# Sparse attention of a decoder trunk: the order of its units, and where the second tile's probabilities are summed

**Profile.** How to read it: one execution, slowest core, us unless ns; L and a number is a source line. 1 busy time by engine, 2 the same in 40 slices (tenths; PEclk the granted TensorE clock), 3 DMA queues, 4 the chain that set the end, 5 groups by cost and what they waited for, 6 DMA issues and landing times.

```text
span 1496.3 us, 21184 instructions
## 1 busy us (share of the span) xinstructions
PE 1478.5 (99%) x7435; PEld 1220.1 (82%) x7437; DVE 1223.5 (82%) x1336; ACT 1077.8 (72%) x1357; POOL 88.0 (6%) x107
## 2 busy tenths in 40 slices
PE   9999999999999999999999999999999999999997
PEld 7888888888867788888888888888888888888885
DVE  5666655556576699999999999999999999999997
ACT  5666644446456588788888888888888888888886
POOL 6000000000033000100000000000000000000101
PEclk9999999999999999999999999999999999999999
DMA  9740466585432479999999999999999999999970
GB/s 344 282 141 29 170 206 205 177 336 177 167 113 85 151 265 411 345 411 403 379 365 401 374 366 391 385 370 384 392 373 377 390 368 367 401 376 373 409 313 29
DMA packets 204843, 448.98 MB, mean 300 GB/s; under 512 B 6730, under 2 KB 39604, under 8 KB 204724
## 3 DMA queue, kind: packets, MB, share of 16 engines
q1 hardware_dynamic: 200832, 432.19, 78.0%
q0 software_dynamic: 3664, 15.74, 2.8%
q10 hardware_dynamic: 292, 0.31, 0.1%
HBM read 442.45 MB, written 9.97 MB: 302 GB/s over the span
## 4 chain that ended last, share of the span: by engine, by line
PE 96%; DVE 2%; ACT 1%; issue 0%; POOLq 0%; DVEq 0%; ACTq 0%
PE ps L1624 20%; PE ps L1619 20%; PE ps L1621 20%; PE ps L838 8%; PE ps L841 8%; PE ps L846 8%; PE ps L1649 2%; PE ps L953 2%; PE ps L982 1%; PE ps L1035 1%; PE ps L808 1%; PE ps L1438 1%; PE ps L1349 1%; PE ps L1600 0%; PE ps L915 0%
## 5 line engine op out<-in xcount | busy, mean ns | idle before, releaser
L2963 DVE TENSOR_TENSOR w_lo<-ring,w_hi 128x1024 fp32r<-128x1024 f32 x672 | 810.8, 1223 | 55.4 <-ACT w_hi L2190 19.0
L2190 ACT ACTIVATE w_hi<-ring 128x1024 fp32r<-128x1024 f32 x672 | 711.5, 1061 | 170.5 <-PE ps L1624 170.2
L1619 PE MATMUL ps<-w_hi,x_hi 128*128 128x512 f32 x896 | 354.7, 396 | 0.0
L1621 PE MATMUL ps<-w_hi,x_lo 128*128 128x512 f32 x896 | 349.7, 390 | 0.0
L1624 PE MATMUL ps<-w_lo,x_hi 128*128 128x512 f32 x896 | 276.5, 390 | 0.4 <-DVE w_lo L2963 0.4
L2300 DVE TENSOR_TENSOR f_w_lo<-ring,f_w_hi 128x1024 fp32r<-128x1024 f32 (+1 forms) x139 | 169.0, 1223 | 113.0 <-ACT f_w_hi L1755 112.5
L1755 ACT ACTIVATE f_w_hi<-ring 128x1024 fp32r<-128x1024 f32 (+1 forms) x139 | 145.4, 1054 | 114.8 <-PE ps L846 114.3
L1624 PEld LDWEIGHTS ps<-w_lo,x_hi 128*128 128x128 f32 x896 | 168.1, 188 | 36.7 <-DVE w_lo L2963 0.8
L1619 PEld LDWEIGHTS ps<-w_hi,x_hi 128*128 128x128 f32 x896 | 168.3, 188 | 33.5
L1621 PEld LDWEIGHTS ps<-w_hi,x_lo 128*128 128x128 f32 x896 | 168.6, 188 | 33.1
L1619 PE MATMUL ps<-w_hi,a_hi 128*128 128x512 f32 x440 | 172.0, 391 | 0.0
(11 more groups left out here) (354 smaller groups left out, 1264.7 us busy)
## 6 DMA issues: line engine op xcount, KB each, us to landing
ring<-in_moe_w_gate SPq DMA_DIRECT2D x56, 2048.0 KB, 10.4
ring<-in_moe_w_up SPq DMA_DIRECT2D x56, 2048.0 KB, 10.4
ring<-in_moe_w_down SPq DMA_DIRECT2D x56, 2048.0 KB, 10.1
ring<-in_ffn_w_gate SPq DMA_DIRECT2D x11, 1024.0 KB, 5.2
ring<-in_ffn_w_up SPq DMA_DIRECT2D x11, 1024.0 KB, 7.4
ring<-in_ffn_w_down SPq DMA_DIRECT2D x11, 1024.0 KB, 5.0
ring<-in_w_in_ab SPq DMA_DIRECT2D x4, 2048.0 KB, 12.6
ring<-in_w_in_c SPq DMA_DIRECT2D x4, 2048.0 KB, 13.1
```

What stands on the lines that cost most here:

```text
L1619: pe.matmul(ps[:, bnk, :], hi, w_h, start=first_ and (bnk != part.open), stop=False, skip_group_check=True)
L1621: pe.matmul(ps[:, bnk, :], lo, w_h, start=False, stop=False, skip_group_check=True)
L2190: sc_.activation(w_hi[:, high_e.k % STAGES, :], raw(slot, q), ACT.Copy).then_inc(hi_ready, 1)
L2963: ve.tensor_tensor(w_lo[:, st, :], raw(slot, q), w_hi[:, st, :].bitcast(F32), ALU.subtract).then_inc(lo_ready, 1)
```

**Timings so far.**

| | before |
|---|---|
| median of 3 runs | 1497.88 us (1497.54 to 1497.9) |
| profiled execution | 1497.81 us, its span 1496.3 us |
| PE busy | 1478.5 us (99%), granted clock 0.998 |
| DVE busy | 1223.5 us (82%) |
| ACT busy | 1077.8 us (72%) |
| POOL busy | 88.0 us (6%) |
| chain that ended last | PE 96%, DVE 2%, ACT 1% |
| NSA's rounds in the span | about 411 to 476 us |

**Task.**

```python
q, kc, vc, ks, vs, kw, vw, gl = jnp.split(h @ w_in, ...)   # 16 heads, 4 kv groups of 64
gates = sigmoid(gl.reshape(B, S, 16, 3))
o_cmp = masked_softmax(q . compress(kc)) @ compress(vc)    # compressed branch, 15 blocks
o_sel = masked_softmax(rot(q) . rot(ks), causal) @ vs      # selected branch
o_win = masked_softmax(rot(q) . rot(kw), causal) @ vw      # window branch
y = gates[..., 0:1] * o_cmp + gates[..., 1:2] * o_sel + gates[..., 2:3] * o_win
```

**Modification.** Three lists of steps are put in another order, on TensorE, ScalarE and VectorE. On ScalarE the exponentials of both tiles of a unit now stand together, with the copy of block 2 of unit `r-2` ahead of them and that of block 0 of unit `r-1` behind them. On TensorE the turn of block 0 of the next unit comes after both weighted sums instead of between them, and three steps of the compressed branch move by a place or two. On VectorE the steps of the compressed branch and some `weigh` and `nsa_block` change places. Besides, the exponentials of tile 1 no longer have `accum_out`, and `weigh` sums the probabilities of both tiles by `tensor_reduce`.

```diff
@@ TensorE
             nsa_scores(1, 1)
+            nsa_turn_q(2)
             hidden_turn()
-            nsa_turn_q(2)
...
             nsa_scores(3, 1)
+            cmp_scores()
             nsa_weighted(1, 0)
-            nsa_probs_turn(2, 0)
-            cmp_scores()
             nsa_weighted(1, 1)
             cmp_back()
+            nsa_probs_turn(2, 0)
...
             nsa_weighted(2, 0)
+            nsa_weighted(2, 1)
             nsa_probs_turn(3, 0)
-            nsa_weighted(2, 1)
...
             nsa_scores(5, 1)
+            cmp_turn()
             nsa_weighted(3, 0)
-            cmp_turn()
             nsa_weighted(3, 1)
...
             nsa_weighted(4, 0)
+            nsa_weighted(4, 1)
             nsa_probs_turn(5, 0)
-            nsa_weighted(4, 1)
...
             nsa_weighted(5, 0)
+            nsa_weighted(5, 1)
             nsa_probs_turn(6, 0)
-            nsa_weighted(5, 1)
             cmp_weighted(2)
@@ ScalarE
             def nsa_exps(a, tt):
-                exps(4 + a, nsa_probs[a % 2], True, tts=[tt], into=sums[:, a % 2, :] if tt else None)
+                exps(4 + a, nsa_probs[a % 2], True, tts=[tt], into=None)
...
             mlp_tanh()
+            nsa_block(0, 0)
             nsa_exps(1, 0)
-            nsa_block(0, 0)
             nsa_q(2)
             nsa_exps(1, 1)
 
+            nsa_block(0, 2)
             nsa_exps(2, 0)
-            nsa_block(0, 2)
+            nsa_exps(2, 1)
             nsa_block(1, 0)
-            nsa_exps(2, 1)
-
+
+            nsa_block(1, 2)
             nsa_exps(3, 0)
-            nsa_block(1, 2)
+            nsa_exps(3, 1)
             nsa_block(2, 0)
-            nsa_exps(3, 1)
-
+
+            nsa_block(2, 2)
             nsa_exps(4, 0)
-            nsa_block(2, 2)
-            nsa_block(3, 0)
             cmp_exps()
             nsa_exps(4, 1)
-
+            nsa_block(3, 0)
...
@@ VectorE
                 ve.wait_ge(probs_ready, 2 * (4 + a) + tt + 1)
-                if tt == 0:
-                    step(ve.tensor_reduce(total, prob_of(nsa_probs[a % 2], True, 0), AX, ALU.add))
+                step(ve.tensor_reduce(total, prob_of(nsa_probs[a % 2], True, tt), AX, ALU.add))
                 step(ve.reciprocal(total, total))
...
             nsa_top(2, 1)
+            weigh(2, 0)
             compressed()
-            weigh(2, 0)
...
             cmp_add()
+            cmp_shift()
 
             nsa_top(4, 0)
+            nsa_block(2)
             weigh(3, 1)
-            nsa_block(2)
-            cmp_shift()
             nsa_top(4, 1)
+            weigh(4, 0)
             cmp_weigh()
 
             nsa_top(5, 0)
-            weigh(4, 0)
+            nsa_block(3)
             weigh(4, 1)
-            nsa_block(3)
             nsa_top(5, 1)
```

More of the change, by code:

```diff
@@ L2113, in _ @@
             mlp_tanh()
+            nsa_block(0, 0)
             nsa_exps(1, 0)
-            nsa_block(0, 0)
             nsa_q(2)
             nsa_exps(1, 1)
+            nsa_block(0, 2)
             nsa_exps(2, 0)
-            nsa_block(0, 2)
+            nsa_exps(2, 1)
             nsa_block(1, 0)
-            nsa_exps(2, 1)
+            nsa_block(1, 2)
             nsa_exps(3, 0)
-            nsa_block(1, 2)
+            nsa_exps(3, 1)
             nsa_block(2, 0)
-            nsa_exps(3, 1)
+            nsa_block(2, 2)
             nsa_exps(4, 0)
-            nsa_block(2, 2)
-            nsa_block(3, 0)
             cmp_exps()
             nsa_exps(4, 1)
+            nsa_block(3, 0)
+            nsa_block(3, 2)
             nsa_exps(5, 0)
-            nsa_block(3, 2)
             cmp_block()
@@ L2141, in _ @@
             nsa_y_high(1)
+            nsa_block(4, 2)
             nsa_exps(6, 0)
-            nsa_block(4, 2)
+            nsa_exps(6, 1)
             nsa_block(5, 0)
-            nsa_exps(6, 1)
+            nsa_block(5, 2)
             nsa_exps(7, 0)
-            nsa_block(5, 2)
+            nsa_exps(7, 1)
             nsa_block(6, 0)
-            nsa_exps(7, 1)
             nsa_block(6, 2)
```

**Predicted.** TensorE was taken as the bound, idle only 3.59 us in the touched stretch. Waits carried through the rounds summed to +2.8 us on the profiled 1497.81, so 1500.6 us, own range 1499.2 to 1502.2.

**After the run.** New time over old: 1.0020, so close to no change.

The changed kernel takes 1500.77 us (median of 22 runs, 1500.19 to 1502.93) against 1498.11 for the kernel before (22 runs): ratio 1.0020, 95% interval 1.0014 to 1.0026, 2.66 us slower. The forecast was +2.8 and 1500.6. It lies within the 0.2% band of the prediction, though its interval excludes no change at all. Eighteen of the 22 executions took at most 1501.29 us at a granted clock of 0.998, as did the profiled one, and four 1502.42 to 1502.93 us at 0.997; no trace here shows in which stage those four had the lower clock.

What follows compares the result with a forecast made beforehand.

Steps and rivals of the forecast that it cites:

- The walk: Sparse attention's rounds, each step at the later of its engine being free and its inputs: +2.8 us by the last turns.
- S(2,0): Scores of unit 2, tile 0, on TensorE, opening round 2: forecast to start at 426.1 us instead of 426.62.
- T(0,·): TensorE's turns of unit 0's blocks: forecast to wait for GpSimd's scaling, until 428.5 us, after a late sum.
- B(0,1): VectorE's copy of unit 0's turned block 1 out of PSUM: forecast late, costing the compressed product 0.6 us.
- W(4,1): Weighted sum of unit 4, tile 1, on TensorE: forecast to wait 1.7 us for VectorE's block copy, the largest single term.
- y_low(0): VectorE step before round 7's scores: forecast to stand 1.7 us in its queue until ScalarE has done the high part.
- T(3,2): TensorE's turn of unit 3's block 2: forecast to wait 1.0 us for ScalarE's copy of block 0, queued behind exponentials.
- Rival 2: VectorE's gate products held by GpSimd's multiplications: slower, about 1502.2 us; chance 0.09.
- 1 (the bank-4 loop): TensorE's turn waits for bank 4, freed only after ScalarE's second-tile exponentials: slower, about 1503 us; chance 0.17.
- 3 (absorbed): The new sums fill only VectorE's gaps in the stretch: no change, 1497.8 us; chance 0.20.
- 4 (faster): New order removes TensorE's waits for ScalarE's copies and exponentials, sums staying beside TensorE's rounds: -2.5 us, 1495.3; chance 0.11.
- check by sums: Seven sums and a late maximum, 9.75 us, set against VectorE's gaps of 9.5: +2.6 to +3.6 us.

Runs made afterwards that it cites:

- short sums: Changed kernel with the second tile's sum taken over 64 of each head's 256 keys: 1495.78 us.
- double sums: Changed kernel with each second tile's sum taken twice in a row on VectorE: 1511.72 us.
- block copies first: Changed kernel with VectorE's copy of block 1 ahead of the sum in rounds 2, 3, 6 and 7: 1500.35 us.
- sums alone: Kernel before, in its old order, with accumulators off and the second tile summed by VectorE: 1501.14 us.
- order alone: Changed kernel's new order of steps on all three engines, with ScalarE's accumulators kept and no new sums on VectorE: 1495.92 us.

**Why the prediction was right, step by step.**

The mechanism held: the sum stands in VectorE's queue ahead of copies and maxima that the others wait for, and the runs with short and double sums show that its length is what costs.

**Sum.** Forecast +2.8, measured +2.66. The walk against the trace, laid together at S(1,0) (423.06 after, 422.55 before): S(2,0) -0.6 (forecast -0.5), S(3,0) +0.85 (+0.9), S(4,0) +1.1 (+1.3), S(5,0) +0.4 (+0.9), S(6,0) +0.3 (+0.6), S(7,0) +2.2 (+2.4), last turns +2.65 (+2.8). That every round lies within 0.5 us of the walk is no luck. That the total is only 0.14 off is in part: the bounds of the sum alone were -1.2 to +0.9, the measured difference is known to 0.9 either way, and the walk had been 0.5 too long at S(5,0). The changed kernel's rows, in the places of the earlier trace rows:

```profile
426.51 0.72 PE L982 MATMUL ps<-att 64*128 64x128 f32 x8
...
435.60 0.71 PE L982 MATMUL ps<-att 64*128 64x128 f32 x8
...
443.52 0.71 PE L982 MATMUL ps<-att 64*128 64x128 f32 x8
...
448.80 0.71 PE L982 MATMUL ps<-att 64*128 64x128 f32 x8
...
457.90 0.72 PE L982 MATMUL ps<-att 64*128 64x128 f32 x8
...
465.25 0.71 PE L982 MATMUL ps<-att 64*128 64x128 f32 x8
...
476.49 1.04 PE L953 MATMUL ps<-ident,att 128*128 128x128 f32 x8
```

**Sum on VectorE.** 1.21 us, and 1.24 to 1.25 with its step, against the 1.22 and 1.25 taken from the maximum of that size. Right. The accumulators' removal was bounded between 0 and 1.1 us; no run separates it, and with the short sums it came to nothing.

**The named waits.** In TensorE's timeline after, T(0,·) waited for GpSimd 1.50 us, the compressed product 0.50 for B(0,1) (forecast 0.6), T(1,1) 0.36 (0.4), cmp_scores 0.57 (0.7), and W(4,1) 1.84 (1.7), its row shown above. That wait is where the lateness shows, and not what it costs: with the block copies first it is 1.5 us shorter, two others are gone, and the time falls by 0.4.

y_low(0) stood 1.61 us at the head of VectorE's queue, as forecast. I had counted that wait among the change's costs, though; the kernel before has it too, with 1.96 us. First the changed kernel, then the one before:

```profile
459.47 0.69 DVE L2407 TENSOR_TENSOR hT_lo<-ps,hT_hi 128x512 fp32r<-128x512 f32 x1 [1.61 <-ACT hT_hi L1832]
```
```profile
457.74 0.69 DVE L2406 TENSOR_TENSOR hT_lo<-ps,hT_hi 128x512 fp32r<-128x512 f32 x1 [1.96 <-ACT hT_hi L1832]
```

What was new is the sum between it and B(4,1), for which W(4,1) waited.

T(3,2) waited 0.69, forecast 1.0, and T(3,1) ahead of it 0.56 for GpSimd, which I had not walked: 1.25 for the pair. The list puts the 0.69 down to GpSimd as well, whose multiplication had ended at 448.45+1.89=450.34. The turn began at 451.74, behind ScalarE's B(3,0), 450.99+0.61=451.60. It is bank 4, as walked:

```profile
448.45 1.89 POOL L717 TENSOR_TENSOR att<-att,coef 128x1024 f32<-128x1024 f32 x1 [4.23 <-DVE coef L2804]
```
```profile
450.99 0.61 ACT L1741 ACTIVATE band<-ps 128x512 f32<-128x512 f32 x1
```

**A term I missed.** Rounds 4 and 5 came out 0.2 to 0.5 us better than walked. Where both weighted sums stand together, their 24 matmuls take 1.46 us to the next step, against 0.59+1.03 apart before. That saves 0.16 us a pair, and three pairs stand so ahead of S(6,0), some 0.5 us. The walk as recorded gives no length for them, so that this is the whole difference is not shown.

**Held gate products.** The walk had one compressed operation held by GpSimd's multiplication; it took 0.56 us instead of 0.18. Rival 2 falls: no gate product was held at all, where three were before (0.42, 0.42 and 1.02 us), and their mean went from 250 to 165 ns. It is the sum in front that moves each product past the multiplication before it: the mean is 165 ns with the sums alone too, and 181 with the order alone. That is 16x0.085=1.4 of the 2.1 us by which VectorE's busy time rose less (52.55-44.99=7.6 us) than the 9.7 of the sums, and most of why I had 55 where 52.55 came.

**Rivals.** 1 (the bank-4 loop) is there but weak: all that putting the old places back in rounds 4, 6 and 7 won was 0.81 us of the stage, of which 0.6 came from the place of one turn, not the 2.5 more that it needed. 3 (absorbed): refused, since the sum costs 4.85 us on top of the new order (1495.92 to 1500.77), and doubling it cost all of its length. 4 (faster): its half about the order was true and worth 2.15 us alone, and the sum took that and 2.7 more. I had treated the order as worth little; the walk was right for the pair and I had not walked the parts. The check by sums was right only in its total: the gaps it let be filled are not fillable, as the double sums show.

**What to carry to other kernels.**

An engine at 70% of a stretch can be its bound as soon as its work sits in front of what two others wait for: count one round of its queue, not its share. Two edits in one stage are judged apart and together: here one gains 2.15 us, the other costs 3.07, and together they cost 2.66, because with VectorE as the bound the new order gains only 0.3 to 0.4 us. When a long wait goes and the time hardly moves, as with the 1.8 us here, look at what the waited-for engine was doing all along. And work that doesn't depend on a late result belongs in front of the step that waits for it: one turn of 0.6 us moved so gave 0.6.

**What the runs showed of the hardware that I had not expected.**

TensorE's granted clock fell in the kernel with double sums, from its level of 2.4 GHz to that of 1.2 in parts of the stage, and in the profiled execution of no other kernel here. Its busy time and granted clock (eighth column) by ten microseconds:

```profile
430.00:440.00 10.00, 9.41 (x82) 6.70 (x80) 9.47 (x19) 4.22 (x12) 3.97 (x3) 0.83 0.00 0
440.00:450.00 10.00, 8.17 (x89) 5.78 (x90) 9.34 (x20) 4.93 (x14) 2.93 (x2) 1.00 0.01 2
450.00:460.00 10.00, 7.79 (x59) 5.46 (x59) 9.66 (x18) 4.89 (x14) 2.93 (x2) 0.75 0.01 2
```

Before the first fall TensorE had waited 2.75 us for T(0,·), up to 429.74. Before the fall at 450 to 460 it had waited 1.83 us for cmp_scores and then 1.82 for T(3,1), and before the one at 470 to 480 2.02 for W(4,1). Behind the fall at 450 to 460 the scores of 128x256 took twice their time:

```profile
457.20 2.08 PE L982 MATMUL ps<-att 64*128 64x256 f32 x8
```

against 1.14, with 0.6 more for the weighted sums behind. Most of this met time in which VectorE was busy anyway. What reached the end is what made VectorE wait: 1.0 us ahead of top(7,0), where the scores of 128x128 had

```profile
472.81 1.23 PE L982 MATMUL ps<-att 64*128 64x128 f32 x8
```

against 0.71, and 0.2 ahead of top(6,0). In the profiled execution of the changed kernel, with TensorE idle 6.7 us of 68 and its longest waits 1.84 and 1.50, the granted clock stayed full; with the double sums it was idle 11.8 of 79.
